# Moving one half of a 31-tap depthwise convolution from VectorE to GpSimd in a two-block transformer kernel

### What does this kernel compute?

```
def conv_module(u, dw_w, dw_b, ln_w, ln_b):
    a, g = jnp.split(u, 2, axis=-1)
    h = a * jax.nn.sigmoid(g)
    h = depthwise_conv(h, dw_w) + dw_b.astype(h.dtype)   # 31 taps per channel
    h = layer_norm(h, ln_w, ln_b)
    return jax.nn.silu(h)
...
y = jnp.concatenate([y_conv, y_diff, y_delta], axis=-1) @ w_out[l]
```

### What was edited?

VectorE's 31 taps are taken out of its list, and its step count falls by 31 per layer. GpSimd's instructions of the convolution stay as many as before, and each now covers both halves of the channels: 2 x 256 elements per partition instead of 256. The weight of a tap is read as two columns, each repeated over 256 tokens, and tap 0 adds the two bias columns. `ctap` takes both of its halves. TensorE's and ScalarE's lists of the layer are as before.

```
-DVE_STEPS, POOL_STEPS, ACT_STEPS = 183, 86, 10
+DVE_STEPS, POOL_STEPS, ACT_STEPS = 152, 86, 10
...
-    def conv_taps(taps):
-        for tap in taps:
-            w, src = k.vec[:, V_TAP + CONV_W + tap:V_TAP + CONV_W + tap + 1], k.cpad[:, 1, tap:tap + S]
-            if tap == 0:
-                st.link(v.tensor_scalar(k.cacc[:, 1, :], src, w, k.vec[:, V_CB + 1:V_CB + 2], ALU.mult, ALU.add))
-            else:
-                st.link(v.scalar_tensor_tensor(k.cacc[:, 1, :], src, w, k.cacc[:, 1, :], ALU.mult, ALU.add))
-
-    J.evac(v, "ca", lay)
-    conv_taps(range(0, 16))
     wait(k.od_sq)
...
-    conv_taps(range(16, CONV_W))
     J.evac(v, ("yd", 1), lay)
...
     for tap in range(CONV_W):
-        sp.link(p.tensor_tensor(k.ctap[:, 0, :], k.cpad[:, 0, tap:tap + S], k.vec[:, V_TAP + tap:V_TAP + tap + 1].to_broadcast([P, S]), ALU.mult))
+        w = bc(k.vec[:, V_TAP + tap:V_TAP + CONV_W + tap + 1:CONV_W].unsqueeze(2), 2, S)
+        sp.link(p.tensor_tensor(k.ctap[:, :, :], k.cpad[:, :, tap:tap + S], w, ALU.mult))
+        add = k.ctap[:, :, :] if tap else bc(k.vec[:, V_CB:V_CB + 2].unsqueeze(2), 2, S)
         if tap == 0:
-            m = p.tensor_tensor(k.cacc[:, 0, :], k.ctap[:, 0, :], k.vec[:, V_CB:V_CB + 1].to_broadcast([P, S]), ALU.add)
+            m = p.tensor_tensor(k.cacc[:, :, :], k.ctap[:, :, :], add, ALU.add)
         else:
-            m = p.tensor_tensor(k.cacc[:, 0, :], k.cacc[:, 0, :], k.ctap[:, 0, :], ALU.add)
+            m = p.tensor_tensor(k.cacc[:, :, :], k.cacc[:, :, :], add, ALU.add)
         if tap == CONV_W - 1:
             m.then_inc(k.conv_done.sem, 1)
```

### Where does the old version spend its time?

One profiled execution on the slowest core, in us unless ns is written; L12 is line 12 of the kernel. 1 busy time (PEld: TensorE's weight loads), 2 busy tenths in 40 slices (PEclk: granted clock), 3 DMA queues, 4 the chain that ended last, 5 costly groups with the idle time before them and its releaser, 6 DMA issues.

```text
span 3189.6 us, 50085 instructions
## 1 busy us (share of the span) xinstructions
PE 2940.0 (92%) x19336; PEld 2505.6 (79%) x19340; DVE 2042.9 (64%) x3738; ACT 1097.2 (34%) x1741; POOL 164.0 (5%) x208
## 2 busy tenths in 40 slices
PE   8887899968699998989999999998898999999997
PEld 6674798868389754879899999886688989999986
DVE  1773785385388433499766666674279966666677
ACT  2421453231255221113344444441012344444443
POOL 0071000034100000000000000000000000000000
PEclk9797899967799999999999999998899999999999
DMA  5100784400288212451355555554343245545564
GB/s 205 67 16 14 284 329 179 167 19 16 106 315 328 95 66 79 154 183 67 132 184 184 184 183 182 218 214 152 120 175 123 84 165 184 184 184 184 184 236 153
DMA packets 77556, 502.31 MB, mean 157 GB/s; under 512 B 9072, under 2 KB 9456, under 8 KB 20592
## 3 DMA queue, kind: packets, MB, share of 16 engines
q1 hardware_dynamic: 71520, 481.72, 41.4%
q10 hardware_dynamic: 5904, 18.71, 1.6%
HBM read 487.82 MB, written 12.58 MB: 157 GB/s over the span
## 4 chain that ended last, share of the span: by engine, by line
PE 63%; DVE 9%; issue 1%; ACT 0%; DMA 0%; POOL 0%; DVEq 0%; ACTq 0%; POOLq 0%
PE bank L772 18%; PE bank L784 18%; PE bank L814 8%; PE bank L1819 4%; PE bank L1773 4%; PE bank L1828 4%; PE bank L1636 2%; PE bank L1656 1%; DVE sb L2044 1%; DVE sb L2037 1%; PE bank L1852 1%; DVE sb L2038 1%; DVE sb L2041 1%; DVE sb L2034 1%; DVE sb L2076 1%; DVE sb L2074 1%
## 5 line engine op out<-in xcount | busy, mean ns | idle before, releaser
L784 PE MATMUL bank<-peer_pass_high,peer_pass_hidden 128*128 128x512 f32 x1344 | 452.4, 397 | 0.0
L772 PE MATMUL bank<-peer_pass_high 128*128 128x256 f32 x1344 | 383.6, 285 | 14.0 <-DVE ring_r L859 14.0
L772 PE MATMUL bank<-peer_pass_high,ring_r 128*128 128x256 f32 x1344 | 385.9, 287 | 0.0
L772 PE MATMUL bank<-hT_r,peer_pass_high 128*128 128x256 f32 x1344 | 381.4, 284 | 0.0
L859 DVE TENSOR_TENSOR ring_r<-ring,peer_pass_high 128x1024 fp32r<-128x1024 f32 x168 | 205.8, 1225 | 197.4 <-ACT peer_pass_high L1364 197.3
L784 PEld LDWEIGHTS bank<-peer_pass_high,peer_pass_hidden 128*128 128x128 f32 x1344 | 253.9, 189 | 53.7
L772 PEld LDWEIGHTS bank<-peer_pass_high 128*128 128x128 f32 x1344 | 257.7, 192 | 22.9 <-issue 14.9
L1364 ACT ACTIVATE peer_pass_high<-ring 128x1024 fp32r<-128x1024 f32 x168 | 178.3, 1061 | 271.2 <-DMA ring<-in_experts 270.3
L784 PE MATMUL bank<-ring_r,peer_pass_hidden 128*128 128x512 f32 x672 | 267.4, 398 | 0.0
L772 PEld LDWEIGHTS bank<-hT_r,peer_pass_high 128*128 128x128 f32 x1344 | 257.9, 192 | 7.0
L772 PEld LDWEIGHTS bank<-peer_pass_high,ring_r 128*128 128x128 f32 x1344 | 257.4, 192 | 0.0
(11 more groups left out here) (348 smaller groups left out, 5687.9 us busy)
## 6 DMA issues: line engine op xcount, KB each, us to landing
ring<-in_experts SPq DMA_DIRECT2D x256, 1024.0 KB, 4.8
ring<-in_w SPq DMA_DIRECT2D x139, 1024.0 KB, 4.9
sb<-in_w_mod SPq DMA_DIRECT2D x48, 1024.0 KB, 6.7
spill<-sb ACTq DMA_DIRECT2D x22, 512.0 KB, 6.4
sb<-spill SPq DMA_DIRECT2D x44, 256.0 KB, 5.0
sb<-in_ln ACTq DMA_DIRECT2D x8, 512.0 KB, 4.8
sb<-in_post ACTq DMA_DIRECT2D x4, 512.0 KB, 4.5
sb<-in_ctx SPq DMA_DIRECT2D x2, 1024.0 KB, 17.4
```

Source lines behind the costliest of these rows:

```text
L772: m = pe.matmul(ps[u][:, 0:S], w, h[:, kt, :], start=(kt, i) == (0, 0), stop=(kt, i) == (KT - 1, 2))
L784: m = pe.matmul(ps[4 + 2 * tb + half][:, :], g[:, t], w, start=False, stop=False, skip_group_check=True)
```

### How fast was the old version?

| | |
|---|---|
| median of three runs | 3185.89 us |
| profiled execution, its own time | 3191.6 us |
| its span in the trace | 3189.6 us |
| TensorE busy | 2940.0 us (92%) |
| VectorE busy | 2042.9 us (64%) |
| ScalarE busy | 1097.2 us (34%) |
| GpSimd busy | 164.0 us (5%) |

### Did it help?

Change in run time: +1.7%.

The changed kernel took 3240.84 us, the median of four runs (3240.14 to 3242.79), beside 3187.36 us for the kernel before on the same chip. The ratio is 1.0169, with a 95% interval of 1.0151 to 1.0186: the change made the kernel slower by 53.5 us. The prediction had said 52.6 us more, and 3238.5 us. The profiled execution took 3246.5 us, 54.9 more than the one profiled before.

The account below looks back on a forecast made before the run. The prediction took GpSimd's convolution, close behind TensorE before the scan's first copy, as what would bound the widened kernel: 27.2 + 0.8 + 24.6 = 52.6 us on the 3185.9 median gives 3238.5 us, range 3224 to 3256.

Parts of the forecast that it names:

- The place: Before the scan's first copy, GpSimd finishes 0.6 us (layer 0) and 2.0 us (layer 1) before it is needed.
- The multiply: GpSimd's convolution multiply at 512 elements per partition would take 1.04 us, against 0.61 at 256.
- The add: GpSimd's convolution add at 512 elements would take 1.27 us, between 1.16 and 1.46, against 0.73 at 256.
- Turns with VectorE: GpSimd's convolution would lose 5.2 us a layer beside VectorE's operations, against 6.5 before.
- Start of the convolution: GpSimd's convolution, behind the scaling multiplies, would start at 176.1 us in layer 0 and 701.4 in layer 1.
- The layers: The scan's first copy would come 27.2 us later in layer 0 and 24.6 us later in layer 1.
- The clock: TensorE would enter layer 0's scan cold after a 30 us wait, like layer 1: +0.8 us.
- The relief: Without VectorE's taps the delta rule's matrices come 6.7 us (layer 0) and 6.8 us (layer 1) earlier, swallowed by the wait.
- Free width: Rival: GpSimd operations cost their issue, not their elements; the convolution stays short, 3177.7 us in total; chance 0.02.
- Full price: Rival: a 2 x 256 GpSimd operation costs two of 256, 2.84 us a tap; total +76, 3261 us; chance 0.05.
- Whole turns: Rival: each VectorE operation with two SBUF inputs costs GpSimd its full length, 10.9 us a layer; 3250 us; chance 0.08.
- The sum: Whole kernel: 27.2 + 0.8 + 24.6 = 52.6 us slower, giving 3238.5 us; chance 0.85.

Follow-up runs that it names:

- half-width run: Changed kernel with GpSimd's convolution back at 256 elements, half 1 zero-filled, VectorE's taps still out: 3181.88 us against 3190.59 for the kernel before, ratio 0.9978.
- hoist of 18: Changed kernel with the first 18 of GpSimd's 31 wide taps moved ahead of the attention's squares: 3196.81 us, ratio 1.002 to the kernel before.

### Why was the prediction right, and which of its steps missed?

- *The place.* Said: GpSimd is 0.6 and 2.0 us from being last, and whatever it takes longer moves the scan. Shown by the releaser of the two copies, and by the half-width run, in which the loss vanishes.
- *The multiply.* Said 1.04, from three widths on one line. Measured 1.04.
- *The add.* Said 1.27, between bounds of 1.16 and 1.46, by the row of 12 elements. Measured 1.26. From 256 to 512 it is 0.53/256 = 2.1 ns an element, and the multiply 1.68.
- *Turns with VectorE.* Said 5.2 us. The convolution of layer 0 took 259.39 - 177.46 = 81.9, of which 76.3 was put on the taps: 5.6. Both of the big losses were there, at 178.90 and 181.41. The size was taken over from the trace before, where a wide operation cost 1.4 us and a mask 0.2; that it came out again fits VectorE's share of a turn (1.6 and 0.4 us), which is the same beside narrow and wide operations.
- *Start of the convolution.* Said 176.1 in layer 0, was 177.46. Two terms were mis-sized. TensorE's transposes were 0.8 us earlier, but the products behind them (L592) took 2.69 us instead of 2.23 (GpSimd's scaling starts at 165.84, said 165.4), and the scaling multiplies took 11.67 us and not 10.7: VectorE, freed from its taps, ran its eight two-input operations beside them. In layer 1 the start was right to 0.3.
- *The layers.* Said 27.2 and 24.6; the copies moved by 28.9 in layer 0 and by 25.5 more in layer 1 (56.2 less the 30.7 with which that layer began late).
- *The clock.* Said that layer 0 would enter the scan cold: 12.07 us for the first step, as in layer 1 before. Said +0.8 for the whole, was +1.35 up to the head transposes behind the scan; the output projection behind it was 1.3 us shorter in this profile (29.1 instead of 30.5) and took that back. Layer 1 began 1.8 us later than these terms explain (30.7 less 28.9), and from its first copy to the end 1.3 us came back (56.2, then 54.9); the prediction had neither, and no experiment asked for their cause.
- *The relief.* Said that the matrices would come out 6.7 us earlier, which would have let the scan's first copy start at 223.8. This step missed: VectorE's last matrix operation ended at 223.62 instead of 226.23, 2.6 earlier. The stage from L1075 to there took 54.1 us before and 57.5 after, since VectorE's two-input operations wait for wide ones of GpSimd as well: the two 1536-wide ones went from 2.00 and 2.28 us to 2.43 and 2.59, and the twelve masks from 9.1 us together to 10.2. The prediction had counted the turns only as GpSimd's loss. It made no difference here, as all of it lay under the wait; it is what the hoist of 18 ran into, where VectorE was the one waited for.
- *The rivals.* Free width fell (2.46 us a tap, not 1.50). Full price fell: a tap of wide operations takes 2.46 us and not 2.84, and even two narrow operations, where they are really issued, take 2.73. Whole turns fell in its price, 5.6 us lost and not 10.9, but not in its mechanism. The prediction held against it that GpSimd lost 1.4 us beside an operation of 2.00, and read the rows as agreeing in kind only. That was a misreading: VectorE's recorded length contains its own wait for GpSimd. In the earlier trace rows L1089 starts at 185.03, while GpSimd's add of 183.56 runs until 185.68, and ends at 187.31, 1.63 us later: so its 2.28 us hold 0.65 of waiting and only some 1.6 for GpSimd to wait for. A turn costs GpSimd that, less its gap and the 0.14 us.
- *The sum.* Said 52.6; 53.5 by the medians, 54.9 between the two profiled executions.

### What carries over to other kernels?

Before work is given to an engine that the page calls idle, look at where in its list the work would stand and how far that engine is from being waited for there: 5% busy over the span was 87% busy in the one stretch that counted, with 0.6 us to spare. The gain lay in the engine's place in time, not in its load: with the same 31 taps moved into stretches in which nobody waits for either engine, the kernel was 0.1 to 0.35% faster. And when two engines take turns, ask what the one that is on the path pays, beginning with its smallest operations.

### What did the runs show of the hardware?

- GpSimd's two-tensor operations by width, undisturbed: multiply with a repeated operand 0.61 us at 256 elements a partition, 0.82 at 384 and 1.04 at 512, add of two different tensors 0.73 at 256 and 1.26 at 512. A second row of 256 in the same instruction costs 0.43 and 0.53 us, a second instruction of 256 costs 0.57 and 0.68 (1.18 - 0.61, 1.40 - 0.72).
- A VectorE operation on two numbers a partition, 0.17 us alone, took 1.12 us beside GpSimd's 512-wide operations. That a chain can lose 6.7 us a layer through its smallest operations, while the long ones between them lose nothing, was not expected.
- The turns are whole in both directions. A 1536-wide VectorE operation with both inputs in SBUF ended 1.61 to 1.63 us after the GpSimd operation in front of it, 38 times in ten profiles, and a GpSimd operation that had to wait ended after VectorE's by its own length less 0.13 to 0.16 us. The recorded length of a VectorE operation contains its wait (2.43 and 2.59 us for some 1.6 of work), and so GpSimd lost only 1.4 us beside it.
- Whether the losses come from the read or the write side was not tried.
